# Weighted V and softmax sums in plain fp32, each head on its own half of the array's columns

## What was changed

The values, the exponentials and the sums stay plain fp32. V is one tile, `v_sb`, in place of `v_hi` and `v_lo`; the probabilities are read where the exponential left them, in `logit`. `weighted_values` makes 2 matmuls per key tile in place of 3: one for each head, with 128 x 64 weights (that head's channels), 144 columns (that head's queries), into partitions 0 to 63 or 64 to 127 of the same 144 columns of the bank. `sums` likewise makes two matmuls with 128 x 64 ones. The result of each is then already packed: the reciprocal reads PSUM, and the multiplication by it is one instruction for both heads. ScalarE's and VectorE's `prob_part`, VectorE's `v_part` and `pack_sums` go; who waited for `v_lo_done` waits for ScalarE's `v_done`, who waited for `p_lo_done` waits for `exp_done`, and the count of `o_done` is one a pair. The order of everything that stays is the same. Cut to its core:

```diff
-        v_hi = at("v_hi", [P, NT * VQ], F32R, VK)
-        v_lo = at("v_lo", [P, NT * VQ], F32R, VK + 8 * KB)
+        v_sb = at("values", [P, NT * VQ], F32, VK)
...
-        p_lo = [at(f"p_lo{i}", [P, NT * Q2], F32R, LP + 9216 * i) for i in range(2)]
-        p_hi = [at(f"p_hi{i}", [P, NT * Q2], F32R, LP + 18432 + 9216 * i) for i in range(2)]
...
-                act.activation(v_hi[:, t * VQ:(t + 1) * VQ], bank(proj_bank(n), VQ), ACT.Copy,
-                               scale=rstd_col[:, t:t + 1]).then_inc(v_hi_done, 1)
+                act.activation(v_sb[:, t * VQ:(t + 1) * VQ], bank(proj_bank(n), VQ), ACT.Copy,
+                               scale=rstd_col[:, t:t + 1]).then_inc(v_done, 1)
...
-            def pack_sums(pair):
-                act.wait_ge(sum_full, pair + 1)
...
-            def prob_part(p, h):
-                c = slice(h * NT * Q2 // 2, (h + 1) * NT * Q2 // 2)
-                act.wait_ge(exp_done, 2 * p + h + 1)
-                act.activation(p_hi[p % 2][:, c], logit[p % 2][:, c], ACT.Copy).then_inc(p_hi_done, 1)
...
-            def v_part(q, t):
-                dve.wait_ge(v_hi_done, NT * q + (V0_ORDER.index(t) if q == 0 else t) + 1)
...
-                dve.wait_ge(sum_packed, 2 * p + 2)
-                dve.reciprocal(row_inv[:, :], sum_own[:, :]).then_inc(inv_done, 1)
+                dve.wait_ge(sum_full, p + 1)
+                dve.reciprocal(row_inv[:, :], bank(7, QN)).then_inc(inv_done, 1)
...
-                for half in range(2):
-                    r, c = slice(half * HD, (half + 1) * HD), slice(half * QN, (half + 1) * QN)
-                    dve.tensor_tensor(o_f32[r, :], bank(PV_BANKS[p])[r, c], row_inv[r, :], ALU.mult).then_inc(o_done, 1)
+                dve.tensor_tensor(o_f32[:, :], bank(PV_BANKS[p], QN), row_inv[:, :], ALU.mult).then_inc(o_done, 1)
...
                 pe.wait_ge(sum_step, 3 * p + 3)
                 if p:
-                    pe.wait_ge(sum_packed, 2 * p)
-                pe.matmul(bank(7, Q2), ones[:, :], sum_tmp[:, 0:Q2], start=True, stop=True).then_inc(sum_full, 1)
+                    pe.wait_ge(inv_done, p)
+                for half in range(2):
+                    mm = pe.matmul(bank(7, QN)[half * HD:(half + 1) * HD, :], ones[:, 0:HD], sum_tmp[:, half * QN:(half + 1) * QN],
+                                   start=True, stop=True)
+                mm.then_inc(sum_full, 1)
...
-                    pe.wait_ge(v_lo_done, NT * (p // 2) + t + 1 if p > 1 else NT)
+                    pe.wait_ge(v_done, NT * (p // 2) + t + 1 if p > 1 else NT)
                     if t % 4 == 0:
-                        pe.wait_ge(p_lo_done, 2 * p + t // 4 + 1)
-                    v, q = slice(t * VQ + p % 2 * P, t * VQ + (p % 2 + 1) * P), slice(t * Q2, (t + 1) * Q2)
-                    pe.matmul(out_v, v_hi[:, v], p_hi[p % 2][:, q], start=(t == 0), stop=False)
-                    pe.matmul(out_v, v_lo[:, v], p_hi[p % 2][:, q], start=False, stop=False)
-                    mm = pe.matmul(out_v, v_hi[:, v], p_lo[p % 2][:, q], start=False, stop=(t == NT - 1))
+                        pe.wait_ge(exp_done, 2 * p + t // 4 + 1)
+                    for half in range(2):
+                        c, q = t * VQ + p % 2 * P + half * HD, t * Q2 + half * QN
+                        mm = pe.matmul(out_v[half * HD:(half + 1) * HD, :], v_sb[:, c:c + HD], logit[p % 2][:, q:q + QN],
+                                       start=(t == 0), stop=(t == NT - 1))
                 mm.then_inc(pv_full, 1)
```

More of the change, by code:

```diff
@@ L607, in logits @@
                                    scale=key_scale[:, t:t + 1]).then_inc(s_used, 1)
-            def pack_sums(pair):
-                act.wait_ge(sum_full, pair + 1)
-                if pair:
-                    act.wait_ge(inv_done, pair)
-                for half in range(2):
-                    r = slice(half * HD, (half + 1) * HD)
-                    act.activation(sum_own[r, :], bank(7)[r, half * QN:(half + 1) * QN], ACT.Copy).then_inc(sum_packed, 1)
             def attn_out(pair):
-                act.wait_ge(o_done, 2 * pair + 2)
+                act.wait_ge(o_done, pair + 1)
                 act.activation(o_t[:, pair * Q2:pair * Q2 + QN], o_f32[:, :], ACT.Copy).then_inc(o_hi_done, 1)
@@ L663, in _ @@
             k_part(2, 1)
-            for h in range(2):
-                prob_part(1, h)
             for p in range(2, PAIRS):
@@ L910, in _ @@
             gate_rows(4, 8)
-            for t in V0_ORDER[0:2]:
-                v_part(0, t)
             dve.wait_ge(proj_full, NT)
@@ L997, in sums @@
                     dve.tensor_tensor(sum_tmp[:, 0:n], a[:, 0:n], a[:, n:2 * n], ALU.add).then_inc(sum_step, 1)
[L999 to L1002, removed]
             split_until(6)
@@ L1044, in _ @@
                     sums(p)
-                    prob_part(p, 0)
-                    prob_part(p, 1)
                     attn_out(p - 1)
                     if p in (2, 4):
[L1049 to L1052, removed]
+                        split_until(U["v", p // 2, 1] + 3)
                 else:
@@ L1055, in _ @@
                     inverse_sums(p - 1)
-                    for t in range(3):
-                        v_part(3, t)
                     shifted(p, 0)
                     shifted(p, 1)
-                    for t in range(3, 5):
-                        v_part(3, t)
                     sums(p)
-                    prob_part(p, 0)
-                    prob_part(p, 1)
-                    for t in range(5, NT):
-                        v_part(3, t)
                     split_until(FIRST_B + 3)
@@ L1226, in bank_free @@
                 if proj[n] == ("k", 0, 1):
-                    pe.wait_ge(v_lo_done, V0_ORDER.index(K1_BANK) + 1)
+                    pe.wait_ge(v_done, V0_ORDER.index(K1_BANK) + 1)
                     return
@@ L1399, in _ @@
             keys(0, 1)
-            pe.wait_ge(v_lo_done, NT)
+            pe.wait_ge(v_done, NT)
             pe.wait_ge(tri_s, 16)
```

37 lines of the change are left out of this document (7 added, 30 removed).

## What the kernel has to compute

```python
q, k, v = jnp.split(h @ w_qkv, 3, axis=-1)          # 16 heads of 64
log_f = jax.nn.log_sigmoid((h @ w_f + b_f).astype(jnp.float32))
cum = jnp.cumsum(log_f, axis=1)
logits = jnp.einsum('bqhd,bkhd->bhqk', q_i, k) * scale
logits = logits + (c_i.transpose(0, 2, 1)[..., :, None] - cum_t[..., None, :])
p = jax.nn.softmax(jnp.where(mask, logits, NEG_INF), axis=-1)
o = jnp.einsum('bhqk,bkhd->bqhd', p.astype(v.dtype), v)
```

## Where the time went without the edit

| | us |
|---|---|
| median of 3 runs (529.57 to 555.59) | 530.55 |
| the profiled execution | 528.67 |
| its span on the slowest core | 526.9 |
| spans of the 8 cores | 524.3 to 526.9 |
| TensorE busy | 509.2 (97%) |
| VectorE busy | 396.3 (75%) |
| ScalarE busy | 358.1 (68%) |
| GpSimd busy | 22.7 (4%) |
| chain that ended last: TensorE, VectorE | 78%, 15% |

### One profiled run, no edit

One profiled execution on the slowest core, in us unless ns is written; L12 is line 12 of the kernel. 1 busy time (PEld: TensorE's weight loads), 2 busy tenths in 40 slices (PEclk: granted clock), 3 DMA queues, 4 the chain that ended last, 5 costly groups with the idle time before them and its releaser, 6 DMA issues.

```text
span 526.9 us, 8483 instructions; the slowest of 8 cores (524.3 to 526.9 us)
## 1 busy us (share of the span) xinstructions
PE 509.2 (97%) x3400; PEld 473.1 (90%) x3400; DVE 396.3 (75%) x542; ACT 358.1 (68%) x610; POOL 22.7 (4%) x33
## 2 busy tenths in 40 slices
PE   4999999999999999999999999999999999999994
PEld 4998888899889998899999999999999878888883
DVE  2976578873388725889688899995887868898873
ACT  5956886643775436856657979894465669898851
POOL 1000001000000000000000130001000000000000
PEclk9989999999999999999999999999999989999998
DMA  8821412110312011131099998878888399999941
GB/s 196 297 78 56 160 40 81 41 40 3 120 40 81 1 71 50 41 121 41 1 282 338 333 336 308 250 267 277 285 261 260 87 314 297 342 346 318 336 156 40
DMA packets 27430, 92.11 MB, mean 175 GB/s; under 512 B 3584, under 2 KB 5120, under 8 KB 27392
## 3 DMA queue, kind: packets, MB, share of 16 engines
q1 hardware_dynamic: 27104, 91.42, 53.2%
q10 hardware_dynamic: 288, 0.16, 0.1%
HBM read 91.04 MB, written 0.52 MB: 174 GB/s over the span
## 4 chain that ended last, share of the span: by engine, by line
PE 78%; DVE 15%; issue 2%; DMA 2%; ACT 2%; SPq 0%; DVEq 0%; ACTq 0%
PE acc L1355 10%; DVE w_lob L833 8%; PE acc L1274 6%; PE acc L1273 6%; PE acc L1275 6%; PE acc L1255 4%; PE acc L1254 4%; PE acc L1253 4%; PE acc L1358 4%; PE acc L1557 3%; PE acc L1558 3%; PE acc L1559 3%; PE acc L1592 3%; PE acc L1590 3%; PE acc L1591 3%; PE acc L1292 2%
## 5 line engine op out<-in xcount | busy, mean ns | idle before, releaser
L833 DVE TENSOR_TENSOR w_lob<-w_rawb,w_hib 128x1024 fp32r<-128x1024 f32 x138 | 163.9, 1231 | 10.7 <-ACT w_hib L516 10.3
L516 ACT ACTIVATE w_hib<-w_rawb 128x1024 fp32r<-128x1024 f32 x138 | 137.6, 1047 | 3.0 <-DMA w_rawb<-in_weights 3.0
L1355 PE MATMUL acc<-h_parts,w_hib 128*128 128x288 f32 x256 | 62.9, 336 | 0.9 <-DVE act_sb L1100 0.9
L1355 PE MATMUL acc<-hidden_parts,w_hib 128*128 128x288 f32 x256 | 63.0, 340 | 0.0
L1358 PE MATMUL acc<-hidden_parts,w_lob 128*128 128x144 f32 x256 | 58.0, 232 | 0.0
L1358 PE MATMUL acc<-h_parts,w_lob 128*128 128x144 f32 x256 | 55.3, 236 | 0.6 <-DVE h_parts L1086 0.6
L1253 PE MATMUL acc<-w_hia,x_gain_parts 128*128 128x256 f32 x192 | 54.5, 284 | 0.0
L1255 PE MATMUL acc<-w_loa,x_gain_parts 128*128 128x256 f32 x192 | 54.3, 283 | 0.0
L1254 PE MATMUL acc<-w_hia,x_gain_parts 128*128 128x256 f32 x192 | 54.3, 283 | 0.0
L605 ACT ACTIVATE logit<-acc,neg_decay_cols,key_scale 128x144 f32<-128x144 f32 x128 | 49.9, 490 | 5.5 <-PE acc L1327 3.4
L1274 PE MATMUL acc<-x_gain_parts,w_hia 128*128 128x512 f32 x128 | 50.1, 391 | 0.0
(11 more groups left out here) (212 smaller groups left out, 1188.2 us busy)
## 6 DMA issues: line engine op xcount, KB each, us to landing
w_rawb<-in_weights SPq DMA_DIRECT2D x138, 512.0 KB, 7.7
w_rawa<-in_weights SPq DMA_DIRECT2D x21, 512.0 KB, 3.3
x_stage<-in_x_t SPq DMA_DIRECT2D x7, 512.0 KB, 10.9
w_vg_raw<-in_w_vg SPq DMA_DIRECT2D x7, 136.0 KB, 11.5
residual<-in_x_own SPq DMA_DIRECT2D x1, 576.0 KB, 6.5
w_rawq<-in_weights SPq DMA_DIRECT2D x1, 512.0 KB, 4.2
gain_row<-in_gain_out SPq DMA_DIRECT2D x1, 512.0 KB, 9.0
out<-y_nat SPq DMA_DIRECT2D x2, 256.0 KB, 2.3
```

The lines of the kernel that those rows point to most:

```text
L516: act.activation(hi[:, :], raw[:, :], ACT.Copy).then_inc(w_hi, 1)
L833: dve.tensor_tensor(lo[:, :], raw[:, :], hi[:, :].bitcast(F32), ALU.subtract).then_inc(w_lo, 1)
L1355: wide = lambda: pe.matmul(dst[:, 0:Q2], hi[:, w], src[:, k * Q2:(k + 1) * Q2], start=first, stop=last)
```

## On the chip

Change in run time: -1.3%.

The changed kernel takes **522.78 us** (median of 4 runs, 522.52 to 523.02), the kernel before, beside it on the same chip, 529.65. The ratio is 0.9868 with a 95% interval of 0.9851 to 0.9885: 1.3% faster, 7.0 us give or take 0.9. The forecast was 522.7 us. The total fits better than its terms do: the softmax sums came with the wrong sign, and two effects, the edges of the half-width stretches and some small waits that ended, stood outside the sum.

The account below looks back on a forecast made before the run. TensorE's start-to-start steps bound the attention stage. Blocks 6.4, sums 0.8, less 0.2, plus 0.8 make 7.8 us off the profiled 528.67, giving 520.9; the median lies 1.9 above, 522.7 us. Range for 8 in 10: 520.3 to 538.8.

Parts of the forecast that it names:

- (a): ScalarE and VectorE, attention stage: removed copies and subtractions are covered by TensorE, costed at nothing up to the last pair.
- (b): Weighted V on TensorE, 8 blocks: the two halves overlap, 2.13 us a block against 3.19, saving 1.06.
- Rival 3: TensorE's 28 whole/half-array changes: each empties the engine, up to 0.165 us, 4.6 us in all; chance 0.08 on rival 1.
- rival 1: Weighted V's 8 blocks: halves run in turn, 0.73 to 1.07 us more each, median 537.8 us; chance 0.27.
- (c): Eight softmax sums on TensorE: overlapped halves take 0.36 us against 0.49, 0.12 less each.
- (d): The reciprocal waits for the PSUM sum instead of a ScalarE copy: no cost.
- (e): Fourth score tile into pairs 4, 6, 7: k's low part leaves about 1.1 us room; some 0.2 us lost in all.
- Rival 4: TensorE: small waits hidden in its full busy time end, saving passes 10.6 us (under 519.9); chance 0.04.
- (f): Last pair: VectorE's queue ends about 0.8 us sooner, so the last two blocks and sum save 0.8, not 2.2.
- (g): After 271 us: VectorE and TensorE alternate as now, the rest shifts whole; cost nothing, upper bound 0.8 us.

Follow-up runs that it names:

- whole-width plain run: Kernel after, but weighted V in plain fp32 matmuls of the whole pair (128 weight columns, 288 streamed), sums still on halves: 534.37 us, ratio 1.0088 to before.
- narrow run: Kernel after, but each weighted V matmul streams only 72 of its 144 columns, the rest of the output left out: 520.63 us.
- experiment with early splits: Kernel after, with ScalarE's three weight splits at the attention's end moved ahead of its last three V copies: 521.09 us, ratio 0.9847.
- run on the same columns: Kernel after, but both heads' weighted V go through the same 64 columns of the array, added into one result: 538.52 us.

## Afterwards

### Why the prediction was right, and where it was not

**(a) Removed work at nothing: right.** The whole-width plain run lost the same copies and was 4.1 us slower than the kernel before, with 0.7 us more in each of its blocks; what came back for the lighter engines is the small waits below.

**(b) The overlap: right in kind, mis-sized by 0.17 us a block.** Pairs of starts 6 ns apart, 16 slots: as said. The forecast put 0.133 us on a slot (2.13 us) as its slow end; the slots are 0.1225, and the block is 2.30 because of the edges. Slots too slow by 0.17, edges left out of the sum at 0.34. Six blocks gave 5.3 us and not 6.4.

**Rival 3, the edges, was not a rival but a part of the truth.** The forecast gave it a chance of its own only on top of rival 1, and nothing in the sum. Its upper price of 0.165 us a change is almost exactly what was measured: 0.34 for two. Its condition holds, with steps of 0.32 and 0.22 us. Its count of 14 stretches stands as well: 14 x 0.34 = 4.8 us. On the forecast's 7.8 that leaves 3.0, and what brought it back to 6.2 were faster slots in blocks and sums (1.0 and 0.8), the last pair (0.45, and its own 0.34 of edges, which VectorE's queue hides), the small waits (0.45) and k's low part (0.2): 3.2. The earlier trace rows spoke against it: 16-column weights at the usual step. The row is right, but it was stretched too far: 16-column weights at that place show no edge, 64-column weights show one, and why they differ is open. The Trainium skill, "TensorEngine Tiling (Array Packing)", Tiling Modes, says that a change of mode drains TensorE; the 0.34 us a stretch are in line with it. Whether the edge is the array running empty, or only the load that comes late (0.35 and 0.20 us of idle in the load's row), no run here separates.

**(c) The sum: wrong sign.** Forecast 0.12 us less each, measured 0.108 more. The overlap is there (two pairs in 0.245 us), but two edges are more than two slots save. Over seven sums that is 1.6 us of the sum's error, the largest miss. The working had all the numbers for it: 0.49 - 0.245 saved, 0.33 lost.

**(d) The reciprocal's source: right**, no wait on it in the timeline.

**(e) k's low part: room right, the loss not.** The 1.1 us of the earlier trace rows are there. Of them 0.77 was used, as the timelines of VectorE and TensorE show in the kernel after (core 6):

```profile
150.68 0.69 DVE L823 TENSOR_TENSOR k_lo<-acc,k_hi 128x512 fp32r<-128x512 f32 x1 [1.72 <-ACT k_hi L532]
```

```profile
151.71 0.29 PE L1261 MATMUL acc<-q_hi,k_hi 128*128 128x288 f32 x1
```

The tile starts 0.34 us after the part's end at 151.37, and the hand-over itself takes 0.15 (148.02 to 148.17 in the narrow run), so it did not wait, and the claim that it starts right behind was wrong. With 0.96 us more the wait came at the named place, 0.85 us of it: some 0.1 us of room was left.

**Rival 4, small waits that end: right in kind, at 0.45 us.** Before, the fifth score tile into pairs 4, 6 and 7 waited 0.13, 0.13 and 0.19 us for a bank that ScalarE, busy with `p_hi`, had not emptied. After, none does. The forecast's "TensorE has no gap to give back" was too strong: a full busy row hides waits of a tenth of a microsecond, since records are longer than steps.

**(f) The last pair: the right cause, 0.8 forecast, 1.25 measured.** VectorE's queue sets the end, as said. From output 6 to the last output part it takes 5.19 us before (266.14 to 271.33) and 3.95 after (259.04 to 262.99). From the first multiplication to the reciprocal and from the second to the output part the steps are 0.59 and 0.35 us shorter, 0.94 where the forecast had 0.8 for multiplications and wait; the steps of the reciprocal (1.09 to 0.96) and of the split (1.25 to 1.08) shrank as well, by 0.3, which it had not counted. The experiment with early splits shows that it is this queue: it gave back 1.2 us.

**(g) The rest shifted whole: right**, 89.7 us on both sides. The transfers' lead held.

The terms went -6.4, -0.8, +0.2, -0.8 and came -5.3, +0.8, 0, -1.25, with -0.45 unforeseen: -7.8 against about -6.2. That the median still fell to within 0.1 us of the forecast is luck: the forecast took 7.8 us from 530.55, and what was measured is 6.9 less than 529.65, so that a start 0.9 too high and a saving 0.9 too large cancelled. Of the 6.9 the stages explain 6.2. The range, not the point, was earned by the working.

### What to carry to other kernels

Two 64-column fp32 products on different halves of the array run at the price of one if they alternate in program order, and every stretch of them pays about a third of a microsecond at its edges: make stretches long, put small half-width pieces beside large ones, and count stretches, not matmuls. Price a change at TensorE by its starts, and give a term that is paid per stretch to each short stretch first: there its sign can turn. Work taken from hidden engines pays only where one of them was last: here at a bank (0.13 to 0.19 us) and in the queue at the stage's end (1.2 us).

### What the runs showed of the hardware

- **Two halves of the array's columns.** 32 plain fp32 records of 144 columns start within 1.9 us on alternating halves, within 3.85 on the same half; a record takes 0.1225 us, and at 72 columns 0.0625. Another PSUM bank makes no difference within one half (0.122 us).
- **Matmuls of the other half are started out of order**, three records overtaken: the second head's first record 6 ns beside the first head's 13th of 16.
- **Their semaphores keep the program's order**, in the one place where it can be told. At the end of the run on the same columns, the sum's last record in program order ends at 271.484 us by its row, but its semaphore moves at 271.703: 0.03 us after the end of the other half's last record (271.672), which started later; elsewhere a semaphore moves 0.02 us behind its own record. So one increment on the last matmul still covered both halves.
- **Loads.** The record of a 64-column load is 137 ns, yet 32 of them fit in 1.0 us on alternating halves, one for each half at a time, so each takes 0.0625 us or less.
- **The clock behind a wait.** In the narrow run TensorE stood idle for 1.4 us at the output products on every core, and on five of the eight the granted clock was at the lower level behind it (0.50 from 258 to 264 us on core 0); in the run with whole-width sums it stood for 1.9 us, with the same behind it on three cores; after the 0.73 us of the kernel after, it stayed at 1.00.
- **The edge** between whole-width and half-width matmuls: 0.14 us in, 0.20 out, whatever the number of streamed columns (144 or 72), and none between half-width lines.
